# Expert products in 64-row tiles on the two column halves of TensorE's array, turns of a step in one go

### What is the reference?

```python
def moe(h, router_w, router_b, w1, b1, w2, b2):
    logits = jnp.matmul(hf, router_w, preferred_element_type=jnp.float32) + router_b.astype(jnp.float32)
    top_val, top_idx = lax.top_k(logits, TOP_K)
    gates = jax.nn.softmax(top_val, axis=-1)
    ...
    def expert_block(args):
        xs, ei = args
        u = xs @ w1[ei] + b1[ei]
        glu, lin = u[:, :D_EXPERT], u[:, D_EXPERT:]
        glu = jnp.minimum(glu, SWIGLU_LIMIT)
        lin = jnp.clip(lin, -SWIGLU_LIMIT, SWIGLU_LIMIT)
        act = glu * jax.nn.sigmoid(SWIGLU_ALPHA * glu) * (lin + 1.0)
        return act @ w2[ei] + b2[ei]
```

### What does the change do?

The rows of a pass are now cut into up to eight tiles of 64 rows instead of up to four blocks of 128, and a pass has three steps instead of six pieces, with 1,024 output columns each. A tile uses 64 columns of the array for its stationary operand; the left half of the array computes 512 of the output columns into PSUM partitions 0 to 63, the right half computes the other 512 into partitions 64 to 127, as two matmuls for each step of the contraction. The bias, the gate of the residual and the activation are laid out accordingly. Gathering, marking and turning of the input rows stay in blocks of 128. The activations of a step are turned for all tiles one after the other, inside the first tile's part of the next step. Indices and gates of a tile of 64 are spread to both partition halves by two small matmuls. Weights have three buffers of 32 KB a partition instead of six of 16 KB, and each tile's output is one indirect DMA.

```diff
-NPC = 6
+HB = 64
+MAXH = MAXB * P // HB
+NS = 3
...
-        wt = [at(f"wt{c}", [P, KT, CW], 16 * KB * c) for c in range(NPC)]
+        wt = [at(f"wt{c}", [P, KT, D], 32 * KB * c) for c in range(NS)]
         xT = [at(f"xT{b}", [P, KT, P], OPND + 20 * KB + 4 * KB * b) for b in range(MAXB)]
-        aT = [at(f"aT{b}", [P, KT, P], OPND + 36 * KB + 4 * KB * b) for b in range(MAXB)]
+        aT = [at(f"aT{b}", [P, KT, HB], OPND + 36 * KB + 2 * KB * b) for b in range(MAXH)]
+        bias = [at(f"bias{c}", [P, CW], OPND + 52 * KB + 2 * KB * c) for c in range(NS)]
+        act_r = [at(f"act_r{b}", [P, SQ], OPND + KB * b) for b in range(MAXH)]
+        onehot = [at(f"onehot{b}", [P, TT, P], OPND + 8 * KB + 4 * KB * b, F32R) for b in range(2)]
+        ut = at("ut", [P, CW], OPND + 16 * KB)
+        sg = at("sg", [P, SQ], OPND + 18 * KB)
+        twice = at("twice", [P, 2, P], OPND + 19 * KB)
...
-        u_bank = [(0, 1), (2, 2), (3, 3), (4, 4)]
+        def u_bank(s, b):
+
+            return bank(s % 2 if b == 0 else 4 - b % 2)
...
+                def weights(s):
+                    sp.wait_ge(m_done, w0 + n_p * (s + 1) + 1)
                     for h in range(2):
                         kt = slice(HK * h, HK * h + HK)
-                        if c < 4:
-                            for s in range(2):
-                                sp.dma_start(wt[c][:, kt, s * SQ:(s + 1) * SQ],
-                                             w1_v[bass.ds(ex, 1), :, kt, s, c * SQ:(c + 1) * SQ].rearrange("e p k n -> (e p) k n")
-                                             ).then_inc(s_wt[c][h], 16)
+                        if s < 2:
+                            for g in range(2):
+                                sp.dma_start(wt[s][:, kt, g * CW:(g + 1) * CW],
+                                             w1_v[bass.ds(ex, 1), :, kt, g, s * CW:(s + 1) * CW].rearrange("e p k n -> (e p) k n")
+                                             ).then_inc(s_wt[s][h], 16)
                         else:
-                            sp.dma_start(wt[c][:, kt, :],
-                                         w2_v[bass.ds(ex, 1), :, kt, (c - 4) * CW:(c - 3) * CW].rearrange("e p k n -> (e p) k n")
-                                         ).then_inc(s_wt[c][h], 16)
-
-                def biases(c):
-                    sp.wait_ge(m_free, w0 + n_p * (c + 1) + 2)
-                    if c < 4:
-                        for s in range(2):
-                            sp.dma_start(bias[c][:, s * SQ:(s + 1) * SQ],
-                                         b1[bass.ds(ex, 1), s * D + c * SQ:s * D + (c + 1) * SQ].to_broadcast([P, SQ])
-                                         ).then_inc(s_bias[c], 16)
-                    else:
-                        sp.dma_start(bias[c][:], b2[bass.ds(ex, 1), (c - 4) * CW:(c - 3) * CW].to_broadcast([P, CW])
-                                     ).then_inc(s_bias[c], 16)
+                            sp.dma_start(wt[s][:, kt, :], w2_v[bass.ds(ex, 1), :, kt, :].rearrange("e p k n -> (e p) k n")
+                                         ).then_inc(s_wt[s][h], 16)
...
-
-                def turn_act(c_, b):
-
-                    it = B * 4 + n * c_ + b
+                n_p, w0, m, M, m2 = ps.n_p, ps.w0, ps.m, ps.M, ps.m2
+
+                def turn_act(s, b):
+
+                    it = B * 2 + n * s + b
                     pe.wait_ge(act_ok, it + 1)
-                    pe.wait_ge(aT_ok, it + 1)
+                    pe.wait_ge(aT_ok, it + (0 if b else 1))
                     for k in range(2):
-                        last = pe.transpose(bank(5)[:, k * P:(k + 1) * P], act_r[b][:, k * P:(k + 1) * P], ident)
+                        last = pe.transpose(bank(5 + b % 2)[:, k * P:(k + 1) * P], act_r[b][:, k * P:(k + 1) * P], ident)
                     last.then_inc(aT_ps, 1)
 
-                def plain(dst, lhs, c_, kts, first):
-
+                def turn_acts(s):
+                    turn_act(s, 0)
+                    for b in range(1, MAXH):
+                        with pe.If(n > b):
+                            turn_act(s, b)
+
+                def products(s, b, kts):
+
+                    dst = u_bank(s, b)
                     for k in kts:
-                        if first and k % HK == 0:
-                            pe.wait_ge(s_wt[c_][k // HK], p * (32 if c_ < 4 else 16) + (32 if c_ < 4 else 16))
-                        last = pe.matmul(dst, lhs[:, k, :], wt[c_][:, k, :], start=(k == 0), stop=(k == KT - 1))
+                        if b == 0 and k % HK == 0:
+                            pe.wait_ge(s_wt[s][k // HK], p * (32 if s < 2 else 16) + (32 if s < 2 else 16))
+                        for g in range(2):
+                            if s < 2:
+                                lhs, w_k = xT[b // 2][:, k, b % 2 * HB:b % 2 * HB + HB], wt[s][:, k, :].rearrange("p (g n) -> p g n", g=2)[:, :, g * SQ:(g + 1) * SQ]
+                            else:
+                                lhs, w_k = aT[b][:, k, :], wt[s][:, k, g * CW:(g + 1) * CW]
+                            last = pe.matmul(dst[g * HB:(g + 1) * HB, :], lhs, w_k, start=(k == 0), stop=(k == KT - 1))
                     return last
 
-                def block_product(c_, b):
-                    dst = bank(u_bank[b][c_ % 2])
+                def room(s, b):
+
                     if b == 0:
-                        if c_ < 2:
-                            pe.wait_ge(m_free, w0 + n_p * (c_ + 5) + 2)
-                        else:
-                            pe.wait_ge(m_free, B * NPC + n * (c_ - 2) + 3)
-                    elif c_ == 0:
-                        pe.wait_ge(m_free, B * NPC + 2)
+                        pe.wait_ge(m_free, w0 + 2 if s == 0 else B * NS + 2 if s == 1 else B * NS + 3)
+                    elif b <= 2:
+                        pe.wait_ge(m_free, B * NS + n * s + 2)
                     else:
-                        pe.wait_ge(m_free, B * NPC + n * (c_ - 1) + (b + 3))
-                    if c_ == 0:
-                        pe.wait_ge(x_ok, B * 2 + (2 * b + 2))
-                    if c_ < 4:
-                        plain(dst, xT[b], c_, range(KT), b == 0).then_inc(m_done, 1)
-                        if c_:
-                            turn_act(c_ - 1, b)
-                    elif c_ == 4:
-                        pe.wait_ge(aT_ok, B * 4 + n + (b + 2))
-                        plain(dst, aT[b], c_, range(HK), b == 0)
-                        turn_act(3, b)
-                        plain(dst, aT[b], c_, range(HK, 6), b == 0)
-                        pe.wait_ge(aT_ok, B * 4 + n * 3 + (b + 2))
-                        plain(dst, aT[b], c_, range(6, KT), False).then_inc(m_done, 1)
+                        pe.wait_ge(m_free, B * NS + n * s + (b + 1))
+
+                def first_step(b):
+                    room(0, b)
+                    if b % 2 == 0:
+                        pe.wait_ge(x_ok, M * 2 + (b + 2))
+                    products(0, b, range(KT)).then_inc(m_done, 1)
+                    if b == 0:
+                        pe.wait_ge(x_ok, (M + m) * 2)
+                        with pe.If(n2 > 0):
+                            find(0, M + m, bank(7))
+                        with pe.If(n2 > 2):
+                            find(1, M + m + 1, bank(2))
+
+                def second_step(b):
+                    room(1, b)
+                    products(1, b, range(KT)).then_inc(m_done, 1)
+                    if b == 0:
+                        turn_acts(0)
+                        pe.wait_ge(dup_go, p + 1)
+                        for h in range(2):
+                            last = pe.matmul(bank(7)[:, 16 + 8 * h:24 + 8 * h], twice[:, h, :], s_mid[:].rearrange("p b v -> p (b v)"), start=True, stop=True)
+                        last.then_inc(dup_ps, 1)
+                        with pe.If(n2 > 4):
+                            pe.wait_ge(idx_ok, M + m + 2)
+                            find(2, M + m + 2, bank(2))
+                        with pe.If(n2 > 6):
+                            pe.wait_ge(idx_ok, M + m + 3)
+                            find(3, M + m + 3, bank(2))
+
+                def third_step(b):
+                    room(2, b)
+                    if b == 0:
+                        pe.wait_ge(aT_ok, B * 2 + (b + 2))
+                        products(2, b, range(HK))
+                        turn_acts(1)
+                        pe.wait_ge(aT_ok, B * 2 + n + (b + 2))
+                        products(2, b, range(HK, KT)).then_inc(m_done, 1)
                     else:
-                        plain(dst, aT[b], c_, range(KT), b == 0).then_inc(m_done, 1)
-
-                for c_ in range(NPC):
-                    for b in range(MAXB):
-                        if c_ == NPC - 1:
-                            with pe.If(n2 > b):
-                                turn_x(b, B + n + b, B + n + max(b - 1, 0), False, B + n + n2)
-                        if b:
-                            with pe.If(n > b):
```

(161 more changed lines are left out.)

261 lines of the change are left out of this document (117 added, 144 removed).

### What does the profiler show before the change?

How to read it: one execution, slowest core, us unless ns; L and a number is a source line. 1 busy time by engine, 2 the same in 40 slices (tenths; PEclk the granted TensorE clock), 3 DMA queues, 4 the chain that set the end, 5 groups by cost and what they waited for, 6 DMA issues and landing times.

```text
span 3150.3 us, 34613 instructions
## 1 busy us (share of the span) xinstructions
PE 2943.9 (93%) x9007; PEld 1550.5 (49%) x9008; DVE 1176.7 (37%) x2637; ACT 443.1 (14%) x923; POOL 267.0 (8%) x194
## 2 busy tenths in 40 slices
PE   3889899696999999999999999999999999999998
PEld 2668556484444444444444444444444444444443
DVE  5469856444323223223233232223332333232322
ACT  4011234321100101000001010101100111100100
POOL 1201000000010100000010101010101001010000
PEclk9999669896999999999999999999999999999999
DMA  6530000226849958799994444266836766566994
GB/s 231 176 119 27 32 1 1 89 87 210 277 112 318 302 175 283 223 308 306 308 308 141 139 133 121 79 174 228 276 131 176 238 188 189 176 200 188 313 309 146
DMA packets 445434, 585.50 MB, mean 186 GB/s; under 512 B 21159, under 2 KB 334979, under 8 KB 442154
## 3 DMA queue, kind: packets, MB, share of 16 engines
q1 hardware_dynamic: 420252, 511.73, 48.7%
q0 software_dynamic: 24976, 71.86, 9.5%
HBM read 547.30 MB, written 36.20 MB: 185 GB/s over the span
## 4 chain that ended last, share of the span: by engine, by line
PE 79%; DVE 7%; issue 7%; DMA 5%; DVEq 2%; ACT 1%; SPq 0%; POOLq 0%; POOL 0%; ACTq 0%
PE pair L841 58%; PE pair L547 8%; DMA out<-yst,s_cur 4%; PE pair L677 2%; PE pair L652 2%; PE pair L789 2%; PE pair L666 1%; PE pair L833 1%; PE pair L802 1%; DVE ut L1506 1%; DVE acc L1200 1%; DVE ada_acc L1117 1%; DVE onehot L1465 1%; DMA ada_first<-in_ada_w 1%; PE pair L744 1%
## 5 line engine op out<-in xcount | busy, mean ns | idle before, releaser
L841 PE MATMUL pair<-wt,xT 128*128 128x512 f32 x3328 | 1488.9, 604 | 7.5 <-issue 6.8
L841 PEld LDWEIGHTS pair<-wt,xT 128*128 128x128 f32 x3328 | 634.3, 194 | 760.6 <-issue 760.6
L1506 DVE TENSOR_TENSOR ut<-pair,bias 128x512 f32<-128x512 f32 x312 | 215.7, 691 | 1452.8 <-PE pair L841 1228.1
L841 PE MATMUL pair<-wt,aT 128*128 128x512 f32 x1664 | 735.2, 593 | 0.0
L841 PEld LDWEIGHTS pair<-wt,aT 128*128 128x128 f32 x1664 | 306.4, 190 | 338.1 <-issue 338.1
L520 POOL DMA_INDIRECT out<-yst,s_cur x104 | 162.9, 1567 | 1165.0 <-DVE yst L1524 1103.4
L1064 ACT ACTIVATE aT<-pair 128x256 f32<-128x256 f32 x208 | 79.7, 383 | 1111.2 <-PE pair L833 1111.2
L1072 ACT ACTIVATE sg<-ut 128x256 f32<-128x256 f32 x208 | 86.6, 417 | 798.8 <-DVE ut L1511 798.8
L1200 DVE SCALAR_TENSOR_TENSOR acc<-uT,taps,acc 128x1024 f32<-128x1024 f32 x116 | 154.7, 1333 | 1.1
L547 PE MATMUL pair<-w_hi,op_hi 128*128 128x512 f32 x320 | 128.5, 402 | 22.3 <-issue 22.3
L498 POOL DMA_INDIRECT xg<-h_dram,g_idx x52 | 51.3, 987 | 1095.5 <-issue 966.2
(11 more groups left out here) (222 smaller groups left out, 1861.1 us busy)
## 6 DMA issues: line engine op xcount, KB each, us to landing
wt<-in_exp_w SPq DMA_DIRECT2D x528, 512.0 KB, 6.5
wt<-in_exp_w SPq DMA_DIRECT2D x132, 1024.0 KB, 7.9
bias<-in_exp_b SPq DMA_DIRECT2D x264, 128.0 KB, 6.5
bias<-in_exp_b SPq DMA_DIRECT2D x66, 256.0 KB, 10.7
ada<-in_ada_w POOLq DMA_DIRECT2D x16, 1024.0 KB, 5.2
stage<-in_w_in SPq DMA_DIRECT2D x10, 1024.0 KB, 7.1
ada_first<-in_ada_w SPq DMA_DIRECT2D x4, 2048.0 KB, 24.3
x_rows<-in_x SPq DMA_DIRECT2D x2, 2048.0 KB, 12.2
```

The lines of the kernel that those rows point to most:

```text
L841: last = pe.matmul(dst, lhs[:, k, :], wt[c_][:, k, :], start=(k == 0), stop=(k == KT - 1))
L1506: ve.tensor_tensor(ut[:], src, bias[c_][:], ALU.add).then_inc(m_free, 1)
```

### How fast was the old version?

| | |
|---|---|
| median of 3 runs | 3156.11 us (3150.18 to 3156.8) |
| the profiled execution's own time | 3152.04 us |
| span of the profile | 3150.3 us |
| PE busy | 2943.9 us (93%) |
| DVE busy | 1176.7 us (37%) |
| ACT busy | 443.1 us (14%) |
| POOL busy | 267.0 us (8%) |
| DMA moved | 585.50 MB, mean 186 GB/s |
| granted TensorE clock, mean | 0.954 of full |

### What happened to the run time?

Run time went up by 3.3%.

The changed kernel took 3260.51 us (median of 4 runs, 3255.03 to 3262.43) against 3154.79 us for the kernel before: ratio 1.0334, 95% interval 1.0317 to 1.0352, so it is 3.3% slower. The profiled execution took 3262.43 us with a span of 3260.7 us.

What follows compares the result with a forecast made beforehand. The prediction took TensorE to bound the expert part, about 2,390 of 3,150 us, with single-block passes near the weight-loading limit. It summed 3,156 - 220 + 40, a little under 3,000 us, and took 2,965 us, range 2,860 to 3,130 us.

Steps and rivals of the forecast that it cites:

- The number of tiles: Expert passes: 78 empty rows a pass leave the last 64 empty in two of three, so 104 - 21 = 83 tiles.
- The two column halves run together: TensorE's expert products: if both array halves run at the same time, a tile costs half a block, about 23 us.
- the strongest way to be slower: Expert products: halves do not run together, 83 tiles at 46 us plus 760, about 4,570 us; slower overall given 0.16.
- Passes with one block are bound by weights: About 17 passes of 45 us leave at most 1 or 2 us each, since the next weights take about 43 us.
- Two tiles cost what a block costs: Expert products: only the roughly 21 empty second halves are saved, 21 x 23 = 480 us of TensorE, not all on the path.
- the 190 forecast: The other 15 or 16 passes, about 35 blocks: 8 or 9 empty halves saved, 190 us.
- 48 in place of 30: Single-block passes: some 30 us were expected to be gained from them.
- What a block costs: TensorE's expert part: 128 rows cost 96 x 0.43 = 41 us, with turns 2,390 / 52 = 46 us.
- Turns made in one go cost some 40 us: Step turns: TensorE waits for VectorE's and ScalarE's last tile, about 1.5 us a pass, 40 us in all.
- Weights in three large slots: Weight buffers: weights are freed in three large slots, not six; named as a cost, without a size.
- A lower clock: TensorE: waiting more, it may be granted a clock below the DMA-bound window's 0.97; no size given.
- 220 us of saved halves: Expert passes: 190 us from the other 15 or 16 passes, plus some 30 us from single-block passes.

### Why was the prediction wrong?

It said 2,965 us, in a range of 2,860 to 3,130 us, and the kernel took 3,260.51 us: slower, where faster had been given 81%.

The main cause is that TensorE's code for a pass is loaded again in every pass of the changed kernel, with a stall each time. The instruction queue of TensorE moved 5.21 MB in place of 0.44 MB, and TensorE stood 412 us ahead of expert products with nothing to wait for that the profile shows, in place of 7 us. With one prefetch hint added for the branch that closes TensorE's loop, and nothing else changed, the instruction queue moved 0.48 MB and the kernel took 3,057.22 us, 3% faster than the kernel before. So the reloads cost about 203 us, more than the whole loss of 106 us.

Step by step:

- *The number of tiles.* From 78 empty rows a pass, 83 tiles of 64 rows were estimated. There are 81, 23 empty halves saved: 9 of them in passes with two or more blocks, as estimated (8 or 9), and 14 in passes with one block. Right.
- *The two column halves run together.* 32 records of 512 columns take 7.09 us, as 16 took 7.03 us. With the right half's matmuls left out altogether the kernel took 3,045.91 us, 11 us less than the complete one with the hint. Right, and what had been named as the strongest way to be slower (no overlap, 4,570 us) did not come.
- *Passes with one block are bound by weights, take 45 us and have 1 or 2 us to gain.* Wrong in size and in direction. There are 20 of them, where about 17 were counted. Seven in a row (one of them with two tiles), each taken from one turn of the input rows to the next in the trace, took 50.6 us each on average before, 54.6 us in the changed kernel and 44.6 us with the hint. In the changed kernel the weights for the next pass stream while TensorE's code comes among them, nine packets of 16 KB a pass, most of them 6 to 7 us apart, and TensorE stalls 16.3 us at the turn (5.4 us on average in the other passes); then all weight slots are full, and the DMA engines stand at a share of 0.02 for 12 us until TensorE has used one up.
- *Two tiles cost what a block costs.* True of the products alone, and this is the term that was mis-sized in what is left with the hint. A pass of two full blocks, with no empty half to save, went from 87.7 to 102.2 us, and still takes 102.5 us with the hint: its 84 us of tile steps stay, and what stands around them grew from 4 to 18 us. Measured from turn to turn of the input rows, the nine passes of two or more blocks that save a half went from 905 to 790 us with the hint, 115 us in place of the 190 forecast; thirteen one-block passes went from 691 to 643 us, 48 in place of 30; and nine passes with no empty half, for which no change was forecast, went from 692 to 758 us, 66 us more.
- *What a block costs.* It was read as 96 records, 0.43 us apart, 41 us. The busy times over the counts give 0.447 and 0.442 us, 43 us. The sum does not depend on it, since its 46 us with turns came from the whole stretch.
- *Turns made in one go cost some 40 us.* TensorE waited 23.0 us with its products and 8.5 us with its turns for ScalarE's copies of turned activations. Near enough for this term in the changed kernel; with the hint TensorE also waited 34.3 us for VectorE's activations. But it was the only wait that was counted; the one for VectorE's marks of the next pass's rows was not.
- *Weights in three large slots.* It was named as a cost with no number. It is not the cause of the loss: the slots are the same in the run with the hint, in which TensorE waits 3.2 us for weights. Biases, queued among the weights, do come late there: VectorE waits 124 us for them (18 us without the hint), and the 34.3 us for activations come from these waits.
- *A lower clock.* The direction was right, the size was not worked out. The granted clock was 0.73 in the window with the one-tile passes, from 0.97, and TensorE was busy 34 of its 60 us, from 56. 81 tiles in three steps of 7.09 us are 1,723 us, and the products were busy 1,842 us; the 119 us more stand mostly in the products right after a stall (8.77 in place of 7.09 us in the first step of one pass). For the kernel before, 52 blocks in three steps of twice 6.9 us are 2,153 us, and 2,224 were measured, 71 us more.

The step that failed is the sum, the time before less 220 us of saved halves plus 40 us of waits: it counted what the change does to work and waits, and had no term for code. The diff shows it, though. The loop body is written out for eight tiles in place of four blocks, each with 48 expert matmuls: 384 where there were 192, each of four instructions.

With the reloads gone, 92 us of the forecast are still missing (3,057 against 2,965 us). TensorE then waits 136 us for the marks of the next pass's rows, which VectorE makes first thing in a pass after a stall of about 9 us at the turn of its own loop; in the kernel before VectorE makes them after the first piece's activations, and TensorE waited 44 us for them. It also waits 34 us for activations that were held up by late biases. That these waits, and the lower clock after them, are those 92 us is argued from the trace; no run took either away.

What stays open is the exact condition of the reload. These kernels show it:

| TensorE's pass loop | code that can be executed | hint | code loaded | time |
|---|---|---|---|---|
| kernel before | up to 1,145 instructions | no | 0.44 MB | 3,154.79 us |
| before, 200 unreached matmuls in the loop | as above, 1,948 in extent | no | 0.48 MB | 3,160.79 us |
| changed, left column half alone | up to 1,195 | no | 0.44 MB | 3,045.91 us |
| the same, 192 unreached matmuls in the loop | as above, 1,966 in extent | no | 0.48 MB | 3,042.89 us |
| changed | up to 1,963 | no | 5.21 MB | 3,260.51 us |
| changed, loop head at the start of a 16 KB piece | up to 1,963 | no | 5.23 MB | 3,255.22 us |
| changed, loop head in the middle of one | up to 1,963 | no | 5.21 MB | 3,254.84 us |
| changed | up to 1,963 | yes | 0.48 MB | 3,057.22 us |

Neither the extent of the loop nor its place decides. What separates the rows is over how much code the executed instructions lie spread, together with the hint. It is not how many are executed in a pass: a pass with one tile uses 192 of the 1,536 product instructions of the changed kernel, and a pass with one block used 192 of the 768 before, yet only the first loads nine packets. Between 1,195 instructions (no reload) and 1,963 (reload) nothing was measured. How the engine chooses what to drop, and why with the hint nothing at all is loaded again, these runs do not show.

The Trainium skill, Runtime: NRT & Kernel Launch, section Instruction fetch mechanics, says that TensorE's instruction memory holds 2,048 instructions, first in, first out, and is refilled in blocks of 16 KiB. The trace agrees on the block: each of the 318 packets has 16 KB. By that capacity, as an estimate from the page's figure, a body of 1,963 instructions and the block that follows it would be at the edge. The same section says that a taken branch to a target outside the current window of two blocks makes the engine wait for its fetch. The trace agrees that TensorE waits at such a branch (16.58 us, with a packet ending shortly before it goes on), but not on the two blocks: the loop of 1,145 instructions, 4.5 blocks, turns without a reload, and so does the one of 1,963 with the hint. The measurement decides.

### What carries over to other kernels?

Count the instructions of a loop body before and after a change that writes more of it out, and look at the instruction queues' bytes in the profile: if they grow with the number of turns, code is being reloaded, and the stall shows as "issue" at the top of the loop. Here the stall was three times as long where the DMA engines were full of weights (16.3 against 5.4 us), so it hit most the passes that are bound by them. A prefetch hint for the closing branch cost one instruction here and gave back 203 us; try it before giving up an idea whose work really shrank.

### What did the runs show of the hardware that had not been expected?

- Two column halves of the array with float32 operands overlap almost wholly: 32 records in 7.09 us against 16 in 7.03 us, and the weight loads (142 to 148 ns each) are hidden too.
- A prefetch hint on the closing branch removed not only the stall there but every reload of the body: 29 code packets in the whole run in place of 318, and none after 818 us.
- The weights came faster in the changed kernel, 386 GB/s in a full stretch of 15 us (1511 to 1526 us) against 351 GB/s in the fastest such stretch between 1290 and 1650 us before (1320 to 1335 us). Packets under 2 KB fell from 334,979 to 42,115, as w1 is now read in rows of 2 KB, not 1 KB. No run took this alone.
- VectorE stalls about 9 us at each turn of its pass loop (290.8 us in 33 waits), and at each of the 32 turns an 8 KB packet on instruction queue 14 ends 4.0 to 4.3 us before it goes on. Queue 14 moved 1.46 MB in the changed kernel and 1.47 MB in the kernel before; there the wait "issue" of VectorE was in the same range (224.7 us in 48 waits, 8.6 us at most), while TensorE waited only 44 us for its marks. So VectorE's code was very likely loaded again in every pass already before the change. A hint on its loop was not tried.
